# Router products and the token list computed in three column groups, the router's partial sums copied ahead of a layer norm's root, and the router's softmax left unnormalised

## What was changed

The router's stationary operand is now the router weight, 32 columns wide (the 16 columns stored twice), and the transposed rows move. The eight products over k go in turn to three column groups: partitions 0 to 31, 32 to 63 and 64 to 95 of one PSUM bank. ScalarE copies the 96 partitions to SBUF (in its program between the tile's other copies and a norm's root), and one product with a 0/1 matrix built by GpSimd sums the three groups and turns the result back to rows by experts; this sum runs one tile later, as does the copy of the logits. In `combine_pool_mix` the router moves ahead of the mixer's products. The token list is made the same way: 32 columns stationary, 128 moving, three groups, a copy on ScalarE and one summing product. The router weight is loaded twice, into both halves. Three VectorE operations that divided the exponentials by their sum are gone, as the gates are divided by the sum of the two chosen anyway. The core of the diff:

```diff
+def router_columns(pe, bank, wr, xT, n):
+
+    for k in range(KD):
+        g = k % RG
+        last = pe.matmul(bank[RW * g:RW * g + RW, 0:n], wr[:, k, :], xT[:, k, 0:n], start=(k < RG), stop=(k + RG >= KD))
+    return last
+
+
+def group_sums(pool, eng, sel, ident, sem):
+
+    eng.tensor_tensor(sel[:, :], ident[0:RG * RW, 0:E], ident[0:RG * RW, RW:RW + E], ALU.add).then_inc(sem, 1)
+    pool.wait_ge(sem, 1)
+    eng.tensor_tensor(sel[:, :], sel[:, :], ident[0:RG * RW, 2 * RW:2 * RW + E], ALU.add).then_inc(sem, 1)
+
...
             nc.gpsimd.tensor_scalar(alpha_i[:, :], const["ident"][:, :], ALPHA, None, ALU.mult).then_inc(q["alpha"], 1)
+            group_sums(pool, nc.gpsimd, sel, const["ident"], q["sel"])
             for j in range(TILES):
                 gather(j)
...
             def router(j):
-                n = rows(ORDER[j])
                 pe.wait_ge(q["cp"], j + 1)
                 if j:
+                    pe.wait_ge(q["rpc"], j)
+                router_columns(nc.tensor, pb[:, 6, :], pm.wr, xT, rows(ORDER[j])).then_inc(q["rp"], 1)
+
+            def router_sum(j):
+                n = rows(ORDER[j])
+                if j == 0:
+                    pe.wait_ge(q["sel"], 2)
+                else:
                     pe.wait_ge(q["ev"], j)
-                for k in range(KD):
-                    last = mm(pb[0:n, 6, 0:E], xT[:, k, 0:n], pm.wr[:, k, :], start=(k == 0), stop=(k == KD - 1))
-                last.then_inc(q["rl"], 1)
+                pe.wait_ge(q["rpc"], j + 1)
+                mm(pb[0:n, 7, 0:E], part[:, 0:n], sel[:, :], start=True, stop=True).then_inc(q["rl"], 1)
 
             for s in steps:
                 if live(s - 3):
                     transposes(s - 3)
+                if live(s - 4):
+                    router_sum(s - 4)
                 if live(s):
                     band(s)
+                if live(s - 3):
+                    router(s - 3)
                 if live(s - 1):
                     products(s - 1)
-                if live(s - 3):
-                    router(s - 3)
...
+            def copy_parts(j):
+                n = rows(ORDER[j])
+                act.wait_ge(q["rp"], j + 1)
+                if j:
+                    act.wait_ge(q["rl"], j)
+                nc.scalar.copy(part[:, 0:n], pb[0:RG * RW, 6, 0:n]).then_inc(q["rpc"], 1)
...
                 if live(s):
                     copy_feats(s)
+                if live(s - 3):
+                    copy_parts(s - 3)
                 if live(s + 1):
                     norm_root(nc, act, qa, s + 1, rows(ORDER[s + 1]), sta, eps)
...
-                nc.vector.tensor_copy(lg[0:rows(i), i, :], pb[0:rows(i), 6, 0:E]).then_inc(q["ev"], 1)
+                nc.vector.tensor_copy(lg[0:rows(i), i, :], pb[0:rows(i), 7, 0:E]).then_inc(q["ev"], 1)
             for s in steps:
-                if live(s - 4):
-                    take_logits(s - 4)
+                if live(s - 5):
+                    take_logits(s - 5)
                 if live(s - 2):
...
-            pool.dma_start(wr[:, :, :], io["w_router"].rearrange("(k p) e -> p k e", p=P)).then_inc(q["in"], 16)
+            for e0 in range(0, RW, E):
+                pool.dma_start(wr[:, :, e0:e0 + E], io["w_router"].rearrange("(k p) e -> p k e", p=P)).then_inc(q["in"], 16)
+            group_sums(pool, nc.gpsimd, sel, const["ident"], q["sel"])
...
             def router(i):
-                n = rows(i)
                 pe.wait_ge(q["cp"], i + 1)
                 if i == 0:
-                    pe.wait_ge(q["in"], 48)
-                if i >= 1:
+                    pe.wait_ge(q["in"], 64)
+                else:
+                    pe.wait_ge(q["rpc"], i)
+                router_columns(nc.tensor, pb[:, 6, :], wr, xT, rows(i)).then_inc(q["rp"], 1)
+
+            def router_sum(i):
+                n = rows(i)
+                if i == 0:
+                    pe.wait_ge(q["sel"], 2)
+                else:
                     pe.wait_ge(q["ev"], i)
-                for k in range(KD):
-                    last = nc.tensor.matmul(pb[0:n, 6, 0:E], xT[:, k, 0:n], wr[:, k, :], start=(k == 0), stop=(k == KD - 1))
-                last.then_inc(q["rl"], 1)
-
-            for i in range(TILES + LAG):
-                if i >= LAG:
+                pe.wait_ge(q["rpc"], i + 1)
+                nc.tensor.matmul(pb[0:n, 7, 0:E], part[:, 0:n], sel[:, :], start=True, stop=True).then_inc(q["rl"], 1)
+
+            for i in range(TILES + LAG + 1):
+                if LAG <= i < TILES + LAG:
                     transpose_x(i - LAG)
+                if i > LAG:
+                    router_sum(i - LAG - 1)
                 if i < TILES:
                     products(i)
-                if i >= LAG:
+                if LAG <= i < TILES + LAG:
                     router(i - LAG)
...
+            def copy_parts(i):
+                n = rows(i)
+                act.wait_ge(q["rp"], i + 1)
+                if i:
+                    act.wait_ge(q["rl"], i)
+                nc.scalar.copy(part[:, 0:n], pb[0:RG * RW, 6, 0:n]).then_inc(q["rpc"], 1)
             for i in range(TILES + LAG):
                 if i >= LAG:
                     copy_x(i - LAG)
+                if i >= LAG:
+                    copy_parts(i - LAG)
                 if i < TILES:
                     norm_root(nc, act, q, i, rows(i), st, eps)
...
-                if i > LAG:
-                    take_logits(i - LAG - 1)
+                if i > LAG + 1:
+                    take_logits(i - LAG - 2)
...
                 load_rows(j + 1, 1 - u)
+            ident = const["ident"]
+            nc.gpsimd.tensor_tensor(group_sum[:, :], ident[0:RG * RW, 0:RW], ident[0:RG * RW, RW:2 * RW], ALU.add).then_inc(r["sum"], 1)
+            pool.wait_ge(r["sum"], 1)
+            nc.gpsimd.tensor_tensor(group_sum[:, :], group_sum[:, :], ident[0:RG * RW, 2 * RW:3 * RW], ALU.add).then_inc(r["sum"], 1)
             pool.wait_ge(r["token_list"], 1)
...
             for c in range(2):
                 pe.wait_ge(r["lanes"], c + 1)
                 for i in range(TILES):
-                    last = mm(pb[:, 7, 0:NBLK], at_lane[c][0:rows(i), i, :], in_block[0:rows(i), c, i, :],
-                              start=(c == 0 and i == 0), stop=(c == 1 and i == TILES - 1))
-            last.then_inc(r["tokens"], 1)
+                    j = TILES * c + i
+                    g = RW * (j % RG)
+                    last = mm(pb[g:g + RW, 7, 0:P], in_block[0:rows(i), c, i, :], at_lane[c][0:rows(i), i, :],
+                              start=(j < RG), stop=(j + RG >= 2 * TILES))
+            last.then_inc(r["parts"], 1)
+            pe.wait_ge(r["sum"], 2)
+            pe.wait_ge(r["part"], 1)
+            mm(pb[:, 4, 0:NBLK], part, group_sum[:, :], start=True, stop=True).then_inc(r["tokens"], 1)
...
             nc.scalar.activation(p[:, :, :], p[:, :, :], ACT.Exp).then_inc(r["ex"], 1)
+            act.wait_ge(r["parts"], 1)
+            nc.scalar.copy(part, pb[0:RG * RW, 7, 0:P]).then_inc(r["part"], 1)
             copy_x(act, nc.scalar.copy, 0, 0, "xca", 0)
...
             dve.wait_ge(r["ex"], 1)
-            link(red(t9[:, 0, :], p[:, :, :], AX, ALU.add))
-            link(nc.vector.reciprocal(t9[:, 0, :], t9[:, 0, :]))
-            link(tt(p[:, :, :], p[:, :, :], per_token(t9[:, 0, :]), ALU.mult))
...
             dve.wait_ge(r["tokens"], 1)
             nc.vector.memset(token[:, NBLK:NBLK + 1], 0)
-            nc.vector.tensor_copy(token[:, 0:NBLK], pb[:, 7, 0:NBLK]).then_inc(r["token_list"], 1)
+            nc.vector.tensor_copy(token[:, 0:NBLK], pb[:, 4, 0:NBLK]).then_inc(r["token_list"], 1)
```

More of the change, by code:

```diff
@@ L57 @@
 E = 16
+RG, RW = 3, 32
 NG = 4
@@ L416, in _ @@
                         dve.wait_ge(s_slots, 16 * n_zeros)
-                    (inverse_norm, keys)[part](t)
+                    if part == 0:
+                        inverse_norm(t)
+                    else:
+                        keys(t)
         @block.gpsimd
@@ L1422, in __init__ @@
         self.w, self.scale = m.sb("w_pool", [P, KD, 256]), m.sb("pool_scale", [P, D])
-        self.wr = m.sb("w_router", [P, KD, E])
+        self.wr = m.sb("w_router", [P, KD, RW])
         self.hist = m.sb("history", [NS * KEEP, D])
@@ L1431, in __init__ @@
                       (self.scale[:, :], io["pool_scale"].to_broadcast([P, D])),
-                      (self.wr[:, :, :], io["w_router"].rearrange("(k p) e -> p k e", p=P)),
+                      (self.wr[:, :, 0:E], io["w_router"].rearrange("(k p) e -> p k e", p=P)),
+                      (self.wr[:, :, E:RW], io["w_router"].rearrange("(k p) e -> p k e", p=P)),
                       (self.hist[:, :], io["state_pool"][0].rearrange("b t d -> (b t) d"))]
@@ L1455, in combine_pool_mix @@
         alpha_i = m.sb("alpha_ident", [P, P])
+        part = m.sb("logit_parts", [RG * RW, P])
+        sel = m.sb("group_sums", [RG * RW, E])
         pb = m.psum("pb", [P, 8, 512])
@@ L1459, in combine_pool_mix @@
```

(49 more changed lines are left out.)

## The computation

```python
def moe_ffn(x, w_router, b_router, w_gate, w_up, w_down):
    Bn, T, D = x.shape
    xt = x.reshape(Bn * T, D)
    probs = jax.nn.softmax((xt @ w_router).astype(jnp.float32) + b_router, axis=-1)
    group_score = lax.top_k(probs.reshape(-1, N_GROUPS, EXPERTS_PER_GROUP), TOP_K)[0].sum(-1)
    best_group = jnp.argmax(group_score, axis=-1)
    in_group = (jnp.arange(N_EXPERTS) // EXPERTS_PER_GROUP)[None, :] == best_group[:, None]
    vals, idx = lax.top_k(jnp.where(in_group, probs, -1.0), TOP_K)
    gates = vals / vals.sum(-1, keepdims=True)
    dense_gate = jnp.sum(jax.nn.one_hot(idx, N_EXPERTS, dtype=jnp.float32) * gates[..., None], axis=1)
    y = jnp.zeros(xt.shape, jnp.float32)
    for e in range(N_EXPERTS):
        h = jax.nn.silu(xt @ w_gate[e]) * (xt @ w_up[e])
        y = y + dense_gate[:, e:e + 1] * (h @ w_down[e]).astype(jnp.float32)
    return y.astype(x.dtype).reshape(Bn, T, D)
...
        x = layer_norm(ALPHA * x + h, prm['ln_mix_g'][layer], prm['ln_mix_b'][layer])
        f = moe_ffn(x, prm['w_router'], prm['b_router'], prm['w_ex_gate'][layer], prm['w_ex_up'][layer], prm['w_ex_down'][layer])
        x = layer_norm(ALPHA * x + f, prm['ln_ffn_g'][layer], prm['ln_ffn_b'][layer])
```

## Baseline

| | |
|---|---|
| median of 3 runs | 1873.38 us (1867.89 to 1879.6) |
| profiled execution, its own time | 1871.33 us |
| its span in the trace | 1869.2 us |
| PE busy | 1576.0 us (84%) |
| DVE busy | 678.6 us (36%) |
| ACT busy | 359.5 us (19%) |
| POOL busy | 210.8 us (11%) |

### Profiler output for the unedited kernel

The page is one execution under the profiler, slowest core; times in us unless marked ns, Lnnn a source line. Parts: engine busy times, 40 slices in busy tenths (PEclk is TensorE's granted clock), DMA queues, the critical chain, the costliest instruction groups (busy, mean ns, idle before and its releaser), DMA issues. The chain is left out here.

```text
span 1869.2 us, 29735 instructions
## 1 busy us (share of the span) xinstructions
PE 1576.0 (84%) x11876; PEld 1008.2 (54%) x11877; DVE 678.6 (36%) x1126; ACT 359.5 (19%) x770; POOL 210.8 (11%) x263
## 2 busy tenths in 40 slices
PE   7999999585359999763999399999599669999978
PEld 5666666364258888731454344444269544444433
DVE  1223540192445454464333411111369431111117
ACT  1322100273022323220000011111122101111111
POOL 3000000000032222030000000000310010000020
PEclk8999999597579999976999599999769779999989
DMA  6630200200110000004112597888420468868534
GB/s 201 251 145 23 45 23 0 83 1 24 29 25 4 4 4 4 10 0 133 37 35 98 172 319 270 275 295 284 170 93 12 170 226 280 299 240 295 188 145 161
DMA packets 137373, 237.09 MB, mean 127 GB/s; under 512 B 20482, under 2 KB 100340, under 8 KB 136987
## 3 DMA queue, kind: packets, MB, share of 16 engines
q1 hardware_dynamic: 113762, 150.94, 24.9%
q0 software_dynamic: 16880, 60.46, 8.8%
q10 hardware_dynamic: 6624, 24.12, 3.2%
HBM read 178.82 MB, written 58.21 MB: 127 GB/s over the span
## 5 line engine op out<-in xcount | busy, mean ns | idle before, releaser
L1995 PE MATMUL ex_pb<-ew_w_gate_up,ex_xT 128*128 x736 | 328.7, 600 | 6.0 <-DVE ex_xT L2035 2.3
L279 PE MATMUL pj_pb<-pj_xT,pj_w 128*128 128x348 f32 (+3 forms) x960 | 281.9, 455 | 0.8 <-ACT pj_xT L299 0.8
L279 PEld LDWEIGHTS pj_pb<-pj_xT,pj_w 128*128 128x128 f32 (+1 forms) x960 | 179.0, 187 | 101.3 <-ACT pj_xT L299 0.8
L1995 PEld LDWEIGHTS ex_pb<-ew_w_gate_up,ex_xT 128*128 128x128 f32 x736 | 137.7, 192 | 164.3 <-issue 163.4
L1978 PE MATMUL ex_pb<-ew_w_down,ex_hiddenT 128*128 x368 | 165.7, 593 | 3.4 <-ACT ex_hiddenT L2060 3.4
L2184 DVE TENSOR_TENSOR ex_hidden<-ex_hidden,ex_pb 128x256 f32<-128x256 f32 x46 | 19.4, 421 | 323.3 <-ACT ex_hidden L2055 323.3
L1978 PEld LDWEIGHTS ex_pb<-ew_w_down,ex_hiddenT 128*128 128x128 f32 x368 | 66.4, 190 | 69.8 <-issue 69.8
L1942 POOL COPY ex_tokens_now<-ex_token_of_slot 128x1 uint32 (+1 forms) x48 | 9.5, 199 | 746.5 <-PE ex_pb L1967 398.6
L1751 PE MATMUL mo_pb<-mo_w,minus_kk_then_y 128*128 128x512 f32 (+1 forms) x144 | 65.7, 611 | 21.4 <-DMA mo_w<-in_w_out 21.4
L2179 DVE COPY ex_y_rows<-ex_pb 128x512 f32<-128x512 f32 x46 | 31.8, 692 | 134.5 <-PE ex_pb L1978 134.5
L402 DVE SCALAR_TENSOR_TENSOR mixed<-pj_pb,v_mu,mixed 128x347 f32<-128x347 f32 (+3 forms) x42 | 24.0, 572 | 144.8 <-ACT mixed L349 144.7
(11 more groups left out here) (420 smaller groups left out, 2354.1 us busy)
## 6 DMA issues: line engine op xcount, KB each, us to landing
ew_w_gate_up<-in_w_ex_gate SPq DMA_DIRECT2D x32, 1024.0 KB, 7.9
ew_w_gate_up<-in_w_ex_up SPq DMA_DIRECT2D x32, 1024.0 KB, 10.6
ew_w_down<-in_w_ex_down SPq DMA_DIRECT2D x32, 1024.0 KB, 12.6
scratch_slots_out<-ex_y_rows ACTq DMA_DIRECT2D x46, 512.0 KB, 4.8
scratch_slots_out<-pj_tmp POOLq DMA_DIRECT2D x4, 4096.0 KB, 13.3
scratch_x_stored<-x_rows SPq DMA_DIRECT2D x16, 512.0 KB
pj_w<-in_w_in SPq DMA_DIRECT2D x7, 1024.0 KB, 9.2
minus_kk_then_y<-in_x_prompt SPq DMA_DIRECT2D x8, 512.0 KB, 5.6
```

What stands on the lines that cost most here:

```text
L279: last = nc.tensor.matmul(product(at)[:, 0:tn], w[:, s % NW, k, c0:c0 + mrows], xT[:, k, x0:x0 + tn], start=(k == 0), stop=(k == KD - 1))
L1995: last = mm(pb[:, 2 + u, :], xT[:, u, k, :], w[:, k, :], start=(k == 0), stop=(k == KD - 1))
```

## Measured

Slower: a run takes 0.78% more time than it did.

The changed kernel is slower: 1887.92 us (median of 8 runs, 1882.11 to 1891.35) against 1872.82 us for the kernel before in the same runs, a ratio of 1.0078 with a 95% interval of 1.0054 to 1.0102. The prediction was 1854 us, faster.

The account below looks back on a forecast made before the run. TensorE was taken as full in mix_out, VectorE and TensorE as nearly full in combine_pool_mix, and VectorE as held by the token list. Gains 6 + 2.5 + 2 + 7 + 2 - 0.5 = 19 us gave 1854 us, between 1845 and 1868.

Parts of the forecast that it names:

- Eight tiles at 0.8 us give 6 us: In mix_out: a router of 0.9 us plus 0.3 us for the sum, against 1.96 us before, gains 6 us.
- 2.5 us at the tail: In mix_out's tail: the router waiting for the logits' copy starts earlier and is shorter, against a longer last chain; 2.5 us net.
- adverse case: Whole kernel: no overlap, routers 0.1 us and token list 1.5 us dearer, loads and waits 5 us; 1878 us, slower given 0.04.
- The rival named: Routers and token lists: column groups don't overlap, each router costs 0.1 us more with its sum; any slowdown given 0.04.
- The token list, 7 us for both layers: In each layer's routing: the list goes from 8.3 to 4.8 us by overlap, 3.5 us a layer, 7 us together.
- the VectorE operations, 2 us: In each layer's routing: three VectorE operations gone save 0.93 us a layer, 2 us together.
- combine_pool_mix, 2 us forecast: In combine_pool_mix: shorter router gains 0.2 to 0.3 us a tile and something at the tail; 2 us net.
- The second load of the router weight, 0.5 us lost: At the start of mix_out: this load competes with w_out's, for which TensorE waits; 0.5 us lost.

## Looking back

### Why the prediction was wrong

The kernel became slower, 1887.92 us against 1872.82, where 1854 us was forecast, because TensorE gained a wait ahead of the products of each of the last five of nine tiles of mix_out, the stage in which it had been busy without a gap, and one more at the stage's tail. The product that sums the three column groups was put ahead of the next tile's products. It writes the bank that VectorE must first have emptied of the tile before's sum, and VectorE makes that 0.17 us copy only at the end of a norm, 5.4 us after it began the residual, the scaled addition at the norm's head. Each wait is about 3.9 us, 23.3 us in six waits, and behind it the granted clock is at the lower of its two levels for a while (0.54 in the 3 us behind one wait, 1.00 again 6 us after it ended): a run of 16 records of products takes 8.56 to 9.80 us, not 7.03, and the 144 records of that group 76.2 us, not 65.7. mix_out went from 165.4 to 192.1 us. The main cause is shown from both sides: moving only VectorE's copy to just behind the residual brought the changed kernel to 1852.84 us (ratio to before 0.9914, 0.9885 to 0.9943), with mix_out 32.8 us shorter, of which 20.4 us are waits (3.3 instead of 23.7) and 10.0 us those products; moving only the sum behind the products brought it to 1855.55 us, and the wait alone, put into the kernel before, made that 1906.83 us (ratio 1.0183, 1.0140 to 1.0225).

The steps one by one:

- **"Eight tiles at 0.8 us give 6 us" and "2.5 us at the tail" in mix_out: the failed step.** What failed is that the prices of the parts were simply subtracted, as if the sum could run as soon as it was issued: its wait stood in the forecast at nothing. The sum's wait stands in the diff, `ev` of the tile before, and the place of VectorE's copy in its loop too; followed over one tile, they show the copy behind the norm and the sum ahead of the products that the next norm needs. The forecast did not do that, though it quoted the sign of it: the router that waits 2.90 us at the tail of the kernel before waits for this very copy. Its adverse case allowed 5 us for added loads and waits; the waits and the clock behind them cost about 33.
- **The size of that gain, without the wait, was also put too high.** The new router and the sum came as priced (0.85 us for 0.9, 0.29 for 0.3), but the old router was priced at 1.96 us, which is the one behind the last products; in a steady tile it takes 1.85. With the copy moved, a steady tile takes 15.76 us instead of 16.34, 0.58 less where 0.8 was forecast. From the third run of products to the last tile's this makes 3.6 us; the tail is 3.5 us shorter; the start took 1.0 us more. Together mix_out gains 6.1 us (165.4 to 159.3), against the 8.5 forecast.
- **The rival named, that the column groups don't overlap, did not happen.** 16 records of 128 columns took 0.85 us. One after the other they would take about 1.72 us, an estimate from 0.43 us for a record of 512 columns in the same stage. That is twofold, as estimated. The Trainium skill, page "TensorE: Matmul & The Clock Gate", section "Measured speedup vs the span model", gives 2.38 times for three column tiles of 32 columns with 512 moving; this trace, with 128 moving and two records for each float32 product, shows 2.0 by that estimate, and no run here has 512 moving.
- **The token list, 7 us for both layers, and the VectorE operations, 2 us: nearly right.** The list went from 8.31 to 5.14 us in layer 0, the three operations gone were 0.93 us, and each layer's routing is 4.1 us shorter, 8.2 together against 9 forecast.
- **combine_pool_mix, 2 us forecast, gained 7.0.** The term was too small. Steady tiles went from about 11.4 to 11.0 us, 0.4 less where 0.2 to 0.3 was forecast, about 2 us over the stretch. The rest is the tail, which the forecast gave only "something". Before, the last products stood ahead of the router, waited 2.12 us and ran partly at the lower clock, and the router followed; now the router fills that gap (start us, us, engine, line, operation, in brackets the idle time before it and what ended it):

```profile
1482.78 0.85 PE L1424 MATMUL cm_pb<-cm_xT,pm_w_router 128*32 128x128 f32 x16 [0.97 <-ACT cm_xT L1616]
1483.76 0.70 PE L1557 MATMUL cm_pb<-x_rows,cm_alpha_ident 128*128 128x256 f32 x2
...
1489.04 1.04 PE L1569 MATMUL cm_pb<-k_ident,x_rows 128*128 128x128 f32 x8
```

  From the transposes of the last tile but two to those of the last but one it is 8.4 us after (1480.64 to 1489.04) and was 11.85 us before (1457.32 to 1469.17). This split was read from the traces and not tested by a run of its own, and the 7.0 us is one pair of profiles: the stage takes 146.5 and 144.6 us in the two kernels without its change and 135.8 to 139.5 us in the four with it.
- **The second load of the router weight, 0.5 us lost: open.** In the changed kernel it does not show: TensorE's waits for w_out are 21.3 and 7.5 us, and were 21.4 and 7.2. But with the same loads they come to 30.0 us in the kernel with the copy moved and 30.8 us in the one with the sum moved, and to 28.6 to 29.0 us in the three kernels that load the router weight once in mix_out. So it may cost up to about 2 us; no run took that load out alone.
- **The copy ahead of the norm's root** costs nothing in a steady tile: the root starts 2.82 us after the residual with it and without it, and the kernels with the copy or the sum moved both keep it and are faster than before.

With mix_out alone put back as before, the kernel took 1859.84 us (ratio 0.9948, 0.9932 to 0.9964). So the stages outside mix_out do gain, and the wait turned a change worth 12 to 16 us into a loss of 15 us.

### What to carry to other kernels

A product that is split off and moved ahead in a full engine's stream brings its waits with it. For each wait, find the instruction that releases it in the other engine's program and ask where that one stands in the same tile, here behind a whole norm. In this kernel, on an engine that was busy all the time, each such wait was paid in full, and in part a second time in the clock behind it. The cure here was order, not speed: the small copy placed just behind the residual, or the sum placed behind the products, both gave the gain back (1852.84 and 1855.55 us, against 1867.64 us for the kernel before beside them).

### What the runs showed of the hardware

A wait of 3 to 4 us on TensorE cost half as much again, or more, where TensorE had been busy before it. With such a wait put alone into the kernel before, six waits of 3.1 us, 18.4 us together, came with 14.0 us of slower records. In the changed kernel, five of the six waits stand ahead of products and the sixth at the tail; the records were 10.5 us slower, 2.1 us for each of the five. At a granted clock of 1.00 the 16 router records in column groups take 0.05 us each on average (0.85 / 16), at 0.50 the 18 records of half a token list 0.11 us each (2.06 / 18). The transposes, which also move 128 columns but are 128 columns wide, take 0.13 us each at the first level (1.04 / 8) and 0.25 at the second (1.97 / 8). So the overlap of the groups held at both levels:

```profile
911.87 1.04 PE L1803 MATMUL mo_pb<-k_ident,x_rows 128*128 128x128 f32 x8
1094.03 1.97 PE L2035 MATMUL ex_pb<-k_ident,ex_x_rows 128*128 128x128 f32 x8 [6.28 <-DMA ex_x_rows<-scratch_x_stored,ex_tokens_now]
```
